# A two-layer encoder trunk on eight cores: layer 0's attention in another order, two first jobs together, factors turned by transposes

### Which function is being tuned?

```python
def trunk(x, p, ...):
    h = x
    for i in range(DEPTH):                                   # DEPTH = 2, D_MODEL = 1024
        a = rmsnorm(h, attn_norm_g[i])
        z = a @ w_in[i]                                      # 1024 x 2304
        q, k, v, gb, gc, u = jnp.split(z, SPLITS, axis=-1)
        q = apply_axial_rope(rmsnorm(q, q_norm_g[i]), cos, sin)     # 8 heads of 64
        k = apply_axial_rope(rmsnorm(k, k_norm_g[i]), cos, sin)     # 2 heads of 64
        o_attn = bidir_gqa(q, k, v)
        o_conv = gb * dwconv3(gc * u, mix_conv_w[i])
        mixed = jnp.concatenate([rmsnorm(o_attn, attn_out_g[i]), rmsnorm(o_conv, conv_out_g[i])], axis=-1)
        h = h + mixed @ w_out[i]
        f = dwconv3(rmsnorm(h, ffn_norm_g[i]) @ w_up[i], ffn_conv_w[i])     # D_FF = 2816
        g, up = jnp.split(f, 2, axis=-1)
        h = h + (jax.nn.silu(g) * up) @ w_down[i]
        h = h + jax.nn.sigmoid(h @ w_ple_gate[i]) * (p[i] @ w_ple_proj[i])
    return h
```

### Which lines change?

- The first two jobs of layer 0 are loaded in halves (tiles 0 to 3 and 4 to 7 of the contraction of both, before the residual's tiles 2 and 3, and 4 to 7), split in halves, and computed together: two tiles of the contraction of the one, then the same two of the other.
- `factor_spread` (and the queries' one of layer 1) uses a transpose instead of a matmul with the identity.
- The sums and factors between the input jobs come later by one to four pieces.
- In layer 0 VectorE takes the row maxima of unit n+2 in unit n, and divides before its second `pt_low`; ScalarE takes each exponential of the next unit ahead of `pt_high`. The halves 3 and 4 of the rotated queries move on (before: units 1 and 2; now: before the first unit and units 3 and 6).
- The first two output jobs of layer 0 go three pieces each, and then one piece each in turn.

```diff
+FIRST_HALF, SECOND_HALF = slice(0, KT // 2 * P), slice(KT // 2 * P, KT * P)
...
-N_OUT_FIRST = 5
+N_LOW_FIRST = 3
+Z_LATER = {3: 3, 6: 4}
...
                     residual(0)
                     sp.dma_start(vc[:, 0, gains], vec[:, 0, gains]).then_inc(gains_set, 16)
-                    w_in_load(l, 0)
+                    for g in range(2):
+                        sp.dma_start(raw[g][:, FIRST_HALF], first_w[g][:, FIRST_HALF]).then_inc(half_in[g], 16)
                     residual(1)
+                    for g in range(2):
+                        sp.dma_start(raw[g][:, SECOND_HALF], first_w[g][:, SECOND_HALF]).then_inc(raw_in[g], 16)
                     residual(2)
                     residual(3)
-                    w_in_load(l, 1)
                     w_in_load(l, 2)
...
-                    mm = nc.tensor.matmul(ps[bank][:, spread_at(l, f) + c0:spread_at(l, f) + c1], by,
-                                          ident[0:rows, 0:rows], start=True, stop=True)
+                    mm = nc.tensor.transpose(ps[bank][:, spread_at(l, f) + c0:spread_at(l, f) + c1], by,
+                                             ident[0:rows, 0:rows])
...
-                        (2, 0): input_sums,
-                        (2, 3): lambda: factor_spread(l, F_IN, "C", T),
-                        (2, 7): lambda: head_sums(l, 0), (3, 0): lambda: head_sums(l, 1),
-                        (3, 2): lambda: head_spread(l, 0), (3, 4): lambda: head_spread(l, 1),
-                        (7, 1): first_scores, (7, 3): lambda: turn_v(l)}
+                        (2, 4): input_sums,
+                        (2, 6): lambda: factor_spread(l, F_IN, "C", T),
+                        (3, 2): lambda: head_sums(l, 0), (3, 3): lambda: head_sums(l, 1),
+                        (3, 5): lambda: head_spread(l, 0), (3, 7): lambda: head_spread(l, 1),
+                        (6, 7): first_scores, (7, 3): lambda: turn_v(l)}
                     for r in (2, 3, 4):
                         between |= {(r + 2, 1): lambda r=r: head_sums(l, r), (r + 2, 4): lambda r=r: head_spread(l, r)}
-                    for g in range(N_QKV + FIRST_MIX[l]):
+                    for pair in range(KT // 2):
+                        for g, (s, k) in enumerate(FIRST_JOBS):
+                            if pair == 0:
+                                pe.wait_ge(half_lo[g], 1)
+                            if pair == KT // 4:
+                                pe.wait_ge(lo_made[s].sem, lo_made[s].done(l, k))
+                            for kt in (2 * pair, 2 * pair + 1):
+                                if g == 0:
+                                    pe.wait_ge(in_lo_made.sem, in_lo_made.done(l, kt))
+                                mm = in_piece(s, l, k, kt)
+                            if kt == KT - 1:
+                                mm.then_inc(job_done[s].sem, 1)
+                    pe.wait_ge(const_in, 16)
+                    for g in range(len(FIRST_JOBS), N_QKV + FIRST_MIX[l]):
                         s, k = slot_of(g)
-                        in_job(s, l, k, phase=0 if g == 0 else None,
-                               between={kt: between[g, kt] for kt in range(KT) if (g, kt) in between})
-                        if g == 0:
-                            pe.wait_ge(const_in, 16)
+                        in_job(s, l, k, between={kt: between[g, kt] for kt in range(KT) if (g, kt) in between})
                 else:
...
-                    ready("A", l, AT_OUT)
-                    out_pieces("A", AT_OUT, range(N_OUT_FIRST), first=True)
-                    ready("B", l, AT_OUT)
-                    out_pieces("B", AT_OUT, (0,))
+                    for s in "AB":
+                        ready(s, l, AT_OUT)
+                        out_pieces(s, AT_OUT, range(N_LOW_FIRST), first=s == "A")
+
+                    def both(n):
+                        for s in "AB":
+                            out_pieces(s, AT_OUT, (n,), first=s == "A")
+
+                    both(3)
                     attn_sums()
-                    out_pieces("B", AT_OUT, (1, 2))
+                    both(4)
                     factor_spread(l, F_ATTN[l], "C", n_own)
-                    out_pieces("B", AT_OUT, range(3, N_OUT_FIRST))
-                    out_pieces("A", AT_OUT, range(N_OUT_FIRST, KT - 1), first=True)
+                    both(5)
+                    both(6)
                     conv_sums()
-                    out_pieces("A", AT_OUT, (KT - 1,), first=True)
-                    out_pieces("B", AT_OUT, (N_OUT_FIRST,))
+                    both(7)
                     factor_spread(l, F_CONV[l], "D", n_own)
-                    out_pieces("B", AT_OUT, range(N_OUT_FIRST + 1, KT))
                     for i in range(1, 4):
                         for s in "AB":
...
+                    def first_high(g, half):
+
+                        s = "AB"[g]
+                        first = half == FIRST_HALF
+                        act.wait_ge(half_in[g] if first else raw_in[g], 16)
+                        nc.scalar.copy(w_hi[g][:].rearrange("p k n -> p (k n)")[:, half],
+                                       raw[g][:, half]).then_inc(half_hi[g] if first else hi_made[s].sem, 1)
+
                     for t in range(KT):
                         act.wait_ge(x_in[t // 2], 16)
                         nc.scalar.activation(in_hi[:, t, :], h[:, t, :], ACT.Copy,
                                              scale=vc[:, l, V_ATTN + t:V_ATTN + t + 1]).then_inc(in_hi_made.sem, 1)
                         if t == 1:
-                            w_high(l)
...
                 norm(0)
                 if l == 0:
+                    w_high(l)
+                    z_high(l, 3)
                     v_high(l)
-                w_high(l)
+                    w_high(l)
                 for n in range(UNITS[l]):
-                    for t in range(TILES):
-                        pt_high(n, t)
-                    if n + 1 < UNITS[l]:
+                    more = n + 1 < UNITS[l]
+                    if l == 0:
+                        if more:
+                            exp(n + 1, 0)
+                        pt_high(n, 0)
+                        if more:
+                            exp(n + 1, 1)
+                            norm(n + 1)
+                        pt_high(n, 1)
+                        if n:
+                            out_low(n - 1)
+                    else:
                         for t in range(TILES):
-                            exp(n + 1, t)
-                        norm(n + 1)
-                    if LAG[l] and n:
-                        out_low(n - 1)
+                            pt_high(n, t)
+                        if more:
+                            for t in range(TILES):
+                                exp(n + 1, t)
+                            norm(n + 1)
                     if l == 0 and n + 1 == UNITS[l]:
                         nc.scalar.activation(warm[:], eps[:], ACT.Sqrt)
-                    if n == 1 and l == 0:
+                    if n == 4 and l == 0:
                         z_high(l, 4)
                     for q in ended_before(l, n):
...
+                    def first_low(g, half):
+
+                        s = "AB"[g]
+                        first = half == FIRST_HALF
+                        if first:
+                            dve.wait_ge(half_hi[g], 1)
+                        else:
+                            dve.wait_ge(hi_made[s].sem, hi_made[s].done(l, 0))
+                        nc.vector.tensor_tensor(w_lo[g][:].rearrange("p k n -> p (k n)")[:, half], raw[g][:, half],
+                                                w_hi[g][:].rearrange("p k n -> p (k n)")[:, half].bitcast(F32),
+                                                ALU.subtract).then_inc(half_lo[g] if first else lo_made[s].sem, 1)
+
                     dve.wait_ge(gains_set, 16)
                     for t in range(KT):
                         low(in_made, (l, t), in_lo[:, t, :], h[:, t, :], in_hi[:, t, :],
                             vc[:, l, V_ATTN + t:V_ATTN + t + 1])
                         if t == 1:
-                            w_low(l, 0)
-                    w_low(l, 1)
-                    add_in(l, 0)
-                    add_in(l, 1)
+                            for g in range(2):
+                                first_low(g, FIRST_HALF)
+                        if t == 3:
+                            for g in range(2):
+                                first_low(g, SECOND_HALF)
+                            add_in(l, 0)
+                        if t == 5:
+                            add_in(l, 1)
...
+
+                tops(0)
+                if l == 0:
+                    z_cosine(l, 3)
+                    z_sines(l, 3)
+                    for t in range(TILES):
+                        norm(0, t)
+                    w_low(l, 8)
+                    z_rope(l, 3)
+                    pads(l, [conv_in])
+                    dve.wait_ge(padded.sem, padded.done(l, 0))
```

(173 more changed lines are left out.)

5 lines of the change are left out of this document (1 added, 4 removed).

### Where does the old version spend its time?

The page is one execution under the profiler, slowest core; times in us unless marked ns, Lnnn a source line. Parts: engine busy times, 40 slices in busy tenths (PEclk is TensorE's granted clock), DMA queues, the critical chain, the costliest instruction groups (busy, mean ns, idle before and its releaser), DMA issues.

```text
span 871.1 us, 12111 instructions; the slowest of 8 cores (867.5 to 871.1 us)
## 1 busy us (share of the span) xinstructions
PE 842.7 (97%) x4676; PEld 716.3 (82%) x4676; DVE 545.3 (63%) x1009; ACT 348.3 (40%) x600; POOL 16.2 (2%) x17
## 2 busy tenths in 40 slices
PE   4999999999999999999999999999999989999998
PEld 3877788778888888888888888887768879999998
DVE  5489888889787777532777775533465865533521
ACT  6337677845354444211444443223223463211210
POOL 0000000000000000000000000000130000000000
PEclk9999999999999999999999999999999998999999
DMA  8432121114233333421232233522149647998971
GB/s 261 122 104 61 49 73 49 50 48 126 68 118 97 97 98 116 122 96 58 95 97 97 97 117 110 162 73 73 34 134 312 198 134 214 287 327 263 311 213 63
DMA packets 31688, 113.75 MB, mean 131 GB/s; under 512 B 5136, under 2 KB 5648, under 8 KB 31376
## 3 DMA queue, kind: packets, MB, share of 16 engines
q1 hardware_dynamic: 31632, 112.98, 42.1%
HBM read 111.22 MB, written 0.44 MB: 128 GB/s over the span
## 4 chain that ended last, share of the span: by engine, by line
PE 79%; DVE 11%; ACT 5%; issue 3%; DMA 2%; SPq 1%; ACTq 0%; DVEq 0%
PE psA L545 9%; PE psB L535 9%; PE psB L536 9%; PE psB L537 9%; PE psA L535 9%; PE psB L545 9%; PE psA L536 9%; PE psA L537 9%; DVE neg_top L1622 1%; ACT probs L1070 1%; DMA mat<-in_mats 1%; DVE w_lo L1310 1%; PE psD L880 1%; PE psC L880 1%; ACT w_hi L918 1%
## 5 line engine op out<-in xcount | busy, mean ns | idle before, releaser
L918 ACT CAST w_hi<-raw 128x1024 fp32r<-128x1024 f32 (+1 forms) x94 | 103.2, 1099 | 116.2 <-PE psA L537 66.0
L1310 DVE TENSOR_TENSOR w_lo<-raw,w_hi 128x1024 fp32r<-128x1024 f32 (+1 forms) x94 | 122.1, 1299 | 10.0 <-ACT w_hi L918 9.8
L535 PE MATMUL psA<-in_hi,w_hi 128*128 128x512 f32 x280 | 112.6, 402 | 10.8 <-DVE w_lo L1310 10.4
L535 PE MATMUL psB<-in_hi,w_hi 128*128 128x512 f32 x280 | 112.5, 402 | 0.5 <-DMA mat<-in_mats 0.4
L537 PE MATMUL psA<-in_hi,w_lo 128*128 128x512 f32 x280 | 109.7, 392 | 0.0
L536 PE MATMUL psA<-in_lo,w_hi 128*128 128x512 f32 x280 | 109.6, 391 | 0.0
L537 PE MATMUL psB<-in_hi,w_lo 128*128 128x512 f32 x280 | 109.2, 390 | 0.0
L536 PE MATMUL psB<-in_lo,w_hi 128*128 128x512 f32 x280 | 109.1, 390 | 0.0
L1200 ACT ACTIVATE mix<-mix,vc 128x512 f32<-128x512 f32 (+1 forms) x88 | 48.9, 556 | 139.7 <-DVE mix L1353 80.5
L535 PEld LDWEIGHTS psA<-in_hi,w_hi 128*128 128x128 f32 x280 | 53.0, 189 | 22.3 <-DVE w_lo L1310 10.4
L545 PE MATMUL psA<-own_in,raw 128*128 128x108 f32 x480 | 61.2, 279 | 3.9 <-DVE mix_win L1365 2.5
(11 more groups left out here) (259 smaller groups left out, 1398.9 us busy)
## 6 DMA issues: line engine op xcount, KB each, us to landing
raw<-in_w_up SPq DMA_DIRECT2D x88, 512.0 KB, 3.8
raw<-in_w_down SPq DMA_DIRECT2D x32, 704.0 KB, 5.8
raw<-in_w_in SPq DMA_DIRECT2D x36, 512.0 KB, 6.0
raw<-in_w_out SPq DMA_DIRECT2D x16, 512.0 KB, 4.3
raw<-in_w_gate SPq DMA_DIRECT2D x16, 512.0 KB, 7.1
h<-in_x SPq DMA_DIRECT2D x4, 512.0 KB, 9.2
mix<-in_w_proj SPq DMA_DIRECT2D x2, 1024.0 KB, 7.5
mix<-mix SPq DMA_DIRECT2D x20, 64.0 KB, 2.0
```

Source lines behind the costliest of these rows:

```text
L535: nc.tensor.matmul(out, hi_w, hi, start=first, stop=False)
L918: nc.scalar.copy(w_hi[g % PARTS][:].rearrange("p k n -> p (k n)")[:, 0:n], raw[ring_of(l, s, k)][:, 0:n]).then_inc(hi_made[s].sem, 1)
L1310: nc.vector.tensor_tensor(w_lo[i][:].rearrange("p k n -> p (k n)")[:, 0:n], raw[ring_of(l, s, k)][:, 0:n], w_hi[i][:].rearrange("p k n -> ...
```

### How long did it take before?

| | |
|---|---|
| median of 3 runs | 873.8 us (870.95 to 874.77) |
| profiled execution | 872.85 us, span 871.1 us on the slowest core (cores 867.5 to 871.1) |
| TensorE matmul busy | 842.7 us, 97% |
| VectorE busy | 545.3 us, 63% |
| ScalarE busy | 348.3 us, 40% |
| the chain that ended last | PE 79%, DVE 11%, ACT 5%, issue 3%, DMA 2% |
| HBM read | 111.22 MB, 128 GB/s over the span |

### What did the forecast say?

The prediction took TensorE to bound the kernel. Savings of 2.7 (start), 3 (factors) and 2 us (attention) sum to 7.7, and 873.8 - 7.7 = 866.1; it predicted 866 us, between 861 and 872.

### Did it help?

The edit hardly moved the run time (+0.46%).

The changed kernel takes 876.51 us (median of 13, 875.08 to 878.3) against 872.35 us of the kernel before: 1.0046 times, 95% interval 1.0034 to 1.0058. It is slower by 4 us, where 866 us was forecast. In the profiled execution the eight cores have spans of 868.9 to 875.3 us, at mean granted clocks of 0.990 to 0.996 (before: 0.996 to 1.0).

A forecast was written before the change was run, and what follows sets the result against it.

The forecast's parts named there:

- TensorE bounds the kernel: Whole kernel: TensorE is busy 842.7 of 871.1 us, so only its idle time and instructions can be saved.
- The start: First two input jobs: loading and splitting weights in halves starts the third job near 21.3 instead of 24.02, saving 2.7 us.
- 16.61 + 1.5 + 4 x 0.68: End of first two jobs: residual wait until 16.61 before, put 1.5 us later, then four pieces of 0.68 us.
- The factors: Spreadings between TensorE's jobs: transposes take 0.60 us instead of 0.89, saving 3 us over about eleven.
- The new order of the attention: Layer 0's attention: maxima taken a unit ahead keep scores and exponentials off TensorE's path, saving 2 us of 6.4 idle.
- The strongest way to the other side: Attention: VectorE's maxima delay weight low parts, 0.6 us in each of 16 units, residual 2 us late; 876 us (slower: 0.08).

### Why was the prediction wrong?

The main cause of the outcome is the order that the change gave ScalarE in layer 0's attention. It puts each exponential of the next unit, and its division, ahead of a cast of this unit's turned probabilities. Both need something from VectorE, a row maximum and a reciprocal, and ScalarE waited 25.1 and 9.6 us for them. Before, it waited 18.7 us for maxima as well, but with the casts already made. Now casts that could have run stood behind these waits, VectorE's low parts stood behind the casts (12.0 us of waits, before none), and behind the low parts stood the emptying of the banks that TensorE needs for its next job. With ScalarE's order of before alone put back, the kernel took 0.9982 of the time before (0.9970 to 0.9994) in place of 1.0046: 5.6 us less. The two ratios were taken on two chips; the traces agree, with a median of 105.2 us for the attention (103.8 to 105.4 on the eight cores) in place of 111.2 (109.7 to 111.7). Whether the exponential or the division weighs more was not tried, nor was ScalarE's new order without VectorE's.

Point by point:

- *TensorE bounds the kernel, and only its idle time and its instructions can be saved.* Right. What it lacked was the other side: new idle time can be made just as easily. That the change acts in the first 215 us missed about 1.7 us that it saves behind the last output piece.
- *The start saves 2.7 us: the first matmul near 7.8, and the third job near 21.3, with only four pieces left behind the last wait for a residual tile.* Less than half of it came. The first matmul came at 7.98 to 8.92 on the eight cores, so this part was nearly right, though the cast of half a tile takes 0.62 us and not half of 1.04. But the wait that counts is that for the first residual tile behind the weights, and it leaves eight pieces: on the slowest core TensorE waited until 18.59 and started the third job 8 x 0.69 us later, at 24.13. (The forecast's own terms, 16.61 + 1.5 + 4 x 0.68, give 20.8 and not 21.3.) By the medians over the cores the third job started at 23.0 in place of 24.2, 1.2 us sooner; on the slowest core 0.1 us was left.
- *The factors save 3 us.* About right. Start and factors alone took 0.9949 of the time before, 4.5 us less; with 1.2 us for the start, about 3 are left. A spreading is four instructions and 0.60 us, as taken from the turning of the values. Between the third job and the first scores, where six spreadings stand, the slowest core took 39.0 us in place of 41.5.
- *The new order of the attention saves 2 us.* This is the step that failed. From the first turning to the first output matmul the changed kernel took 109.7 to 111.7 us on its eight cores, where the kernel before took 104.3 to 104.4: 5 to 7 us lost in place of 2 saved. The two ratios leave a loss of about 8.5 us for that half of the change, with the output jobs. I counted the idle time of TensorE that was there to win, looked at VectorE alone, and took the maxima a unit ahead for the whole of it. I did not follow ScalarE's queue, whose exponential now comes first, nor the jobs whose banks come free only behind it.
- *The first output jobs in turn* had no term in the sum. They cost as well: with three pieces of the first job instead of five ahead of the second, TensorE reached the second bank before VectorE had emptied it and waited 2.5 us, and 1.5 us at the third job. Putting back that order, on top of ScalarE's, gave 0.9931 (0.9913 to 0.9949) in place of 0.9982, 4.5 us less. The traces agree: the stretch to the last output piece took 47.4 us in place of 51.8 on seven of the eight cores, where the clock fell behind the wait of 2.5 us, and in place of 50.2 on the one where it did not.
- *The strongest way to the other side*, VectorE at the maxima of unit n+2 while TensorE needs the low part of a weight behind them, was named with 876 us, and the time was 876.5. That the number agrees is luck: it was summed from 0.6 us in each of 16 units, and the loss came from four waits, the falls of the clock behind them, and ScalarE's order, which it did not name. A part of it is true. With VectorE's new order kept and the two others undone, a wait of 2.3 us for the low part of a weight stays near 82 us, which the kernel before does not have. But the attention then took 103.7 to 103.8 us on five cores and 105.2 to 105.3 on the three where the clock fell behind this wait, against 104.4 before: VectorE's order, with the query halves moved on, wins 0.6 us or loses 0.9. The whole kernel took 0.9931 of the time before in place of 0.9949 with start and factors alone, with intervals that overlap.

The clock made long waits dearer. In the changed kernel four waits of 2.6 to 2.9 us on the slowest core were each followed by some microseconds in which part of the time was granted at 1.2 GHz and not 2.4 (mean 0.56 over 3.5 us behind one of them, so 1.5 us lost). With ScalarE's order of before, the attention took 105.2 to 105.4 us on the five cores on which the clock fell once and 103.8 on the three on which it did not, so a fall costs about 1.5 us. In the changed kernel's attention it fell two or three times on each core. By that price (an estimate) this is 3 to 4.5 us, half to two thirds of what the attention lost. Waits of 1.6 us had no fall behind them. "TensorE: Matmul & The Clock Gate" of the Trainium skill has this in its Part 1, by which the default state is the throttled one and activity releases it; the trace agrees, with the 0.56 behind a stop of 2.85 us on the slowest core, though on two of the eight cores another stop of 2.85 us had no fall behind it.

Three waits on VectorE stay in the best kernel made here, of 2.3, 1.6 and 1.6 us in the attention. They came with VectorE's new order; what would take them away was not tried.

### What carries over to other kernels?

Before moving an instruction forward on an engine that works in order, ask what ends its own wait, and what already runnable work it will stand in front of: here the exponential waited for a maximum and the division for a reciprocal, and the cast behind them was what VectorE and, behind it, TensorE needed. The kernel before waited 18.7 us at the same exponentials and lost little by it, as the casts stood ahead of them. Follow the effect around the loop to the resource that comes free last, in this case a bank; ScalarE, busy for only 67% of that stretch, held up an engine that should be busy all the time. And when pieces of a job are moved to start its neighbour sooner, look at what frees the neighbour's bank.

### What did the runs show of the hardware?

- The length of TensorE's wait did not settle whether the granted clock fell behind it. In the changed kernel the same wait of 2.85 us, near 82 us, was followed by a fall on six of the eight cores (mean 0.51 to 0.69 over 3.5 us) and on two by a clock of 1.00. With ScalarE's order of before the wait there was 2.3 us, with a fall on five of the eight, and that of 2.5 us in the output jobs had one on seven. Waits of 1.63 us had none on any core.
- With the same instructions and one such fall more, the attention took 105.2 to 105.4 us in place of 103.8, and the output jobs 51.8 in place of 50.2: about 1.5 us for each fall.
- A spreading of a factor by matmuls with the identity, in fp32, shows eight matmuls for four blocks, a transpose of the same blocks four. "TensorE: Matmul & The Clock Gate" of the Trainium skill gives about 275 ns for a bf16 transpose of 128x128 in a kernel in its Part 4; the mean of the fp32 transposes of a factor is 272 to 274 ns here, and four that follow one another take 0.60 us.
- The cast of half a weight tile (512 columns) took 0.62 us where that of the whole one took 1.04: halves cost more than half, and two of them 0.2 us more than one whole.
